# Every sixth weight slab of the experts has its low part made by GpSimd

## The chip, the cores and the metric

The kernel runs on one core of a Trainium2 chip. Its time is the device time of one execution in microseconds (us), the median of several runs. Lower is better. A core has TensorE (PE) for products, VectorE (DVE), ScalarE (ACT) and GpSimd (POOL) for work on elements, and a sync engine (SP) that here issues loads. Each engine runs its own instructions in the order written; semaphores order them against one another.

## What is computed

The reference sends 256 rows of width 1024 through two blocks. The first is a hybrid layer (four mixers, then a gated feed-forward). The second has a retention layer with a dense feed-forward and a Fourier layer with a mixture of eight experts, of which each row uses two. The change touches the experts alone:

```python
def moe_swiglu(h, w_router, w_gate, w_up, w_down):
    ...
    top_val, top_idx = lax.top_k(logits, TOP_K)      # TOP_K = 2
    ...
    for e in range(N_EXPERTS):                       # 8
        out = out + gates[:, e:e + 1] * swiglu(t, w_gate[e], w_up[e], w_down[e])

def swiglu(t, w_gate, w_up, w_down):
    return (jax.nn.silu(t @ w_gate) * (t @ w_up)) @ w_down
```

All is in float32. An expert's gate and up weights are 1024 x 3584, its down weights 3584 x 1024.

## The kernel before

**Two parts.** A product in full precision is made of three products of a shorter type (fp32r): each operand is split into a high part (the value rounded to that type) and a low part (what is left), and high x high, low x high and high x low are added up. Activations and weights are both split on the chip.

**Slabs.** All weights come as slabs of 128 partitions x 2048 elements, 1 MB each, 474 of them in one sequence: 138 for everything ahead of the experts (`MOE` = 138), then 42 for each of the eight experts (`PER_EXPERT` = 42, `END` = 474). A slab n passes four engines:

1. The sync queue (`sync_slabs`, L381) loads it into one of six raw buffers (`NRAW`). For slab n it first waits until the low part of slab n-6 has been made, since that reads the same raw buffer.
2. ScalarE (`scalar_split`, L956) waits for the load and for TensorE's end of slab n-3 (`slab_used`), and copies the raw slab into one of three high buffers, `w_hi` (L964).
3. VectorE (`vector_split`, L1327) waits for the high part (`split_hi`) and subtracts it from the raw slab into one of three low buffers, `w_lo` (L1333); this counts the semaphore `split_lo`.
4. TensorE (`tensor_slab`, L406) waits for `split_lo` and uses both parts.

**An expert** has seven tiles of 512 hidden columns. Its 42 slabs come in the order gate, gate, up, up for tile 0; then for each of tiles 1 to 6 gate, gate, up, up and two down slabs of the tile before; and last the two down slabs of tile 6. TensorE follows that order (`tensor_experts`, L877): `tensor_hidden` (products L839 to L841, one bank for the gate and one for the up projection), `tensor_turn_act` (L849, turns the activations of the tile before), `tensor_down` (L861 to L863). Between the gate and the up projection of tile 0 stands `tensor_give_back` (L871, L872), which sends the expert before back to its rows; behind the up projection of tile 0 the pick is turned (L898 to L900), which needs two columns that VectorE copies at L1871 (`gates_copied`); in tile 6 the rows of the next expert are gathered (L827).

**VectorE's order** in an expert is written out in `vector_experts` (L1852): the subtracts of slabs, two or more in a row, stand among its other work, `vector_give_back` (L1845), the copy of L1871, `vector_act` (silu times up, L1829), `vector_pick` (L1808, L1811), `vector_act_low` (low part of the activations, L1835), `vector_gathered` (L1818) and `ye_lo` (L1896).

**GpSimd** (`pool_program`, L391) issues three loads of constants, the last at about 702 us, and has no more work.

Of the kernel before, what the change touches and what calls it, by code (L numbers as in the profile page):

```python
# [7 lines left out]
F32 = mybir.dt.float32  # L8
# [4 lines left out]
ALU = mybir.AluOpType  # L13
# [23 lines left out]
NRAW = 6  # L37
# [70 lines left out]
MOE = FNET + KD // 2  # L108
PER_EXPERT = 6 * TILES
END = MOE + NE * PER_EXPERT  # L110
# [7 lines left out]
PARTS = {NORM1: 0, NORM2: 1, MIX0: 2, FFN0: 3}  # L118

SUM_BANK = (0, 4, 0, 4, 4)  # L120


class Signals:
# [172 lines left out]
def pair(a):  # L296
    return a.rearrange("p (c s) -> p c s", c=2)
# [83 lines left out]
def sync_slabs(k, sync, slabs, first):  # L381

    for n, source in enumerate(slabs, first):
        if n >= NRAW:
            sync.wait_ge(k.sem["split_lo"], n - NRAW + 1)
        out = k.raw_slab(n).rearrange("p (k n) -> p k n", k=source.shape[1])
        sync.dma_start(out, source).then_inc(k.raw_landed[n % NRAW], 16)

# [2 lines left out]
def pool_program(k, pool, staged):  # L391

    sem = k.sem
    pool.wait_ge(sem["x_landed1"], 16)
    pool.dma_start(k.stage[:, :], staged[0, :, :]).then_inc(sem["stage_landed"], 16)
    pool.wait_ge(sem["stage_landed"], 16)
    pool.wait_ge(sem["merged_lo"], 4)
    pool.dma_start(k.stage[:, :], staged[1, :, :]).then_inc(sem["stage_landed"], 16)
    pool.wait_ge(sem["stage_landed"], 32)
    pool.wait_ge(sem["x_added"], 12)  # L400
    pool.dma_start(k.stage[:, :], staged[2, :, :]).then_inc(sem["stage_landed"], 16)
    pool.wait_ge(sem["stage_landed"], 48)

def tensor_slab(k, pe):  # L406

    n = k.tensor_slab
    pe.wait_ge(k.sem["split_lo"], n + 1)
    k.tensor_slab += 1  # L410
    return k.hi_slab(n), k.lo_slab(n)


def stationary_pair(pe, out, w_hi, w_lo, x_hi, x_lo, start, stop, **kw):

    pe.matmul(out, w_hi, x_hi, start=start, stop=False, **kw)  # L416
    pe.matmul(out, w_hi, x_lo, start=False, stop=False, **kw)  # L417
    return pe.matmul(out, w_lo, x_hi, start=False, stop=stop, **kw)  # L418
# [9 lines left out]
def tensor_features(k, pe, bank):  # L428

    hi, lo = tensor_slab(k, pe)  # L430
    hi, lo = (a.rearrange("p (k n) -> p k n", k=KD) for a in (hi, lo))
    for c in range(2):
        out = k.ps[:, bank, c * S:(c + 1) * S]
        for i in range(KD):
            mm = stationary_pair(pe, out, hi[:, i, c * P:(c + 1) * P], lo[:, i, c * P:(c + 1) * P],
                                 k.ht_hi[:, i, :], k.ht_lo[:, i, :], i == 0, i == KD - 1)
    mm.then_inc(k.sem["slab_used"], 1)


def tensor_first_features(k, pe, bank, norm):  # L440

    hi, lo = tensor_slab(k, pe)
    hi, lo = (a.rearrange("p (k n) -> p k n", k=KD) for a in (hi, lo))
    clear_banks(k, pe, [bank])
    for i in range(0, KD, 2):
        for x, parts, ready in ((k.ht_hi, (hi, lo), "h_hi"), (k.ht_lo, (hi,), "h_lo")):
            pe.wait_ge(k.sem[ready], 4 * PARTS[norm] + i // 2 + 1)
            for c in range(2):
                for ii in (i, i + 1):
                    for w in parts:  # L450
                        mm = pe.matmul(k.ps[:, bank, c * S:(c + 1) * S], w[:, ii, c * P:(c + 1) * P], x[:, ii, :],  # L451
                                       start=False, stop=False, skip_group_check=True)
    mm.then_inc(k.sem["slab_used"], 1)
# [17 lines left out]
def tensor_sum(k, pe, r, i, y_hi, y_lo, last):  # L471

    hi, lo = tensor_slab(k, pe)
    hi, lo = (a.rearrange("p (k n) -> p k n", k=2) for a in (hi, lo))
    pairs = [(c, f) for c in range(2) for f in range(KD)] if not last else \
        [(c, 2 * b + f) for b in range(4) for c in range(2) for f in range(2)]
    for c, f in pairs:
        mm = stationary_pair(pe, k.ps[:, SUM_BANK[r] + f // 2, f % 2 * S:(f % 2 + 1) * S],
                             hi[:, c, f * P:(f + 1) * P], lo[:, c, f * P:(f + 1) * P],
                             y_hi[:, 2 * i + c, :], y_lo[:, 2 * i + c, :], False, False, skip_group_check=True)  # L480
        if last and c == 1 and f % 2 and f < KD - 1:
            mm.then_inc(k.sem["sum_done"], 1)
    mm.then_inc(k.sem["slab_used"], 1)
# [843 lines left out]
def vector_split(k, dve, end=MOE + NE * PER_EXPERT):  # L1327

    n = k.vector_slab
    if n >= end:  # L1330
        return
    dve.wait_ge(k.sem["split_hi"], n + 1)
    dve.tensor_tensor(k.lo_slab(n), k.raw_slab(n), k.hi_slab(n).bitcast(F32), ALU.subtract).then_inc(k.sem["split_lo"], 1)  # L1333
    k.vector_slab += 1
# [56 lines left out]
def vector_sum(k, dve, r, steps, norm):  # L1391

    sem = k.sem
    for i in range(steps - 1):
        vector_split(k, dve)
    for b in range(4):
        if b < 3:
            dve.wait_ge(sem["sum_done"], 3 * r + b + 1)
        else:
            dve.wait_ge(sem["slab_used"], LAST_ROWS[r] + 1)  # L1400
        c = slice(2 * b, 2 * b + 2)
        dve.tensor_tensor(k.xt[:, c, :], pair(k.ps[:, SUM_BANK[r] + b, :]), k.xt[:, c, :], ALU.add).then_inc(sem["x_added"], 1)
        if b >= 2:
            vector_add_square(k, dve, norm, b - 1)
    vector_add_square(k, dve, norm, 3)


def vector_start(k, dve):
# [8 lines left out]
    for b in range(1, 4):  # L1417
        vector_add_square(k, dve, NORM1, b)
    vector_split(k, dve)
    dve.wait_ge(sem["params_landed"], 16)  # L1420
    vector_norm(k, dve, NORM1)
    vector_split(k, dve)

    small = k.small
# [510 lines left out]
def build(nc, x, packed, lasting, staged, w_in, w_branch, w_o, w_gate_up, w_down, ret_w_in, ret_w_out,  # L1935
          dense_gate, dense_up, dense_down, fnet_w, moe_gate, moe_up, moe_down, out):
    with ExitStack() as ctx:
        k = Kernel(nc, ctx)
        expert_weights = expert_slabs(moe_gate, moe_up, moe_down)
        nc.scalar.dma_start(k.params[:, :], packed).then_inc(k.sem["params_landed"], 16)  # L1940
        sync_loads(k, nc.sync, x, lasting)
        sync_slabs(k, nc.sync, weight_slabs(w_in, w_branch, w_o, w_gate_up, w_down, ret_w_in, ret_w_out, dense_gate, dense_up,
                                            dense_down, fnet_w) + expert_weights, 0)
        pool_program(k, nc.gpsimd, staged)
        tensor_program(k, nc.tensor)
        scalar_program(k, nc.scalar)
        vector_program(k, nc.vector)
        assert k.tensor_slab == k.scalar_slab == k.vector_slab == END
        wait_for_result(k, nc, 0)
        most = nc.values_load(k.most[0:1, 0:1], min_val=0, max_val=S)  # L1950
        with nc.If(most > P):
            sync_slabs(k, nc.sync, expert_weights, END)
            for _ in range(2):
                scalar_split(k, nc.scalar, END + NE * PER_EXPERT)
                vector_split(k, nc.vector, END + NE * PER_EXPERT)
            tensor_experts(k, nc.tensor, 1)
            scalar_experts(k, nc.scalar, 1)
            vector_experts(k, nc.vector, 1)
            wait_for_result(k, nc, 1)
        tensor_finish(k, nc.tensor)  # L1960
        scalar_finish(k, nc.scalar)
        vector_finish(k, nc.vector)
        sync_finish(k, nc.sync, out)
# [55 lines left out]
```

## Time and profile before

| | us |
|---|---|
| median of 3 runs | 2060.82 |
| lowest and highest of them | 2059.54, 2061.84 |
| the profiled execution, its own time | 2061.13 |
| its span, first to last instruction | 2059.8 |
| TensorE busy in the span | 1967.3 |
| VectorE busy | 1425.6 |
| ScalarE busy | 1127.4 |
| GpSimd busy | 1.9 |

The experts run from about 990 to 2030 us. The durations read from the trace are those of the profiled execution. TensorE's products are pipelined, so that one starts 0.23 us after the other while each is drawn as 0.4 us long; its place in time is read from the starts. The loading of the stationary operand has rows of its own (PEld). A row of the timeline gives the start, the duration, the engine, the line and operation, what is written and read, and in brackets how long the engine stood idle before and what ended that.

### The profile page before, as it was taken

To read this page: it belongs to the slowest core of one execution; us is meant where nothing else is said; L and a number is where in the kernel's file an instruction comes from. 1 tells how busy PE (TensorE), PEld (TensorE's weight loads), DVE (VectorE), ACT (ScalarE), POOL (GpSimd) and SP (SyncE) were. 2 spreads that over 40 slices of the span, in tenths; PEclk is the share of its full clock that TensorE was granted. 3 is DMA by queue.
4 is the path that set the end of the run, shared out by engine and by line. 5 is a ranking of instruction groups with operands and counts; after the bars stand their busy time and mean duration, and the time that the engine had idled before them with its cause. 6 is when DMAs were issued, how large, how long until landed. Compare 5 with 4: busy or idle time off the path is not lost.

```text
span 2059.8 us, 27404 instructions
## 1 busy us (share of the span) xinstructions
PE 1967.3 (96%) x11940; PEld 1737.3 (84%) x11940; DVE 1425.6 (69%) x1144; ACT 1127.4 (55%) x871; POOL 1.9 (0%) x7
## 2 busy tenths in 40 slices
PE   7999999997999999998899999999999999999995
PEld 7999989997997899978788787887878878788784
DVE  5475755546556655444688888888888888888884
ACT  3365444434333444323476666776767667677673
POOL 0000000000000000000000000000000000000000
PEclk9999999998999999998899999999999999999998
DMA  8634545553552465532599998999989999899990
GB/s 272 184 103 143 189 158 187 179 190 117 184 185 87 142 197 184 185 102 82 179 366 331 340 366 302 366 331 328 366 300 366 339 334 366 300 362 342 335 363 35
DMA packets 261680, 503.94 MB, mean 245 GB/s; under 512 B 7728, under 2 KB 106160, under 8 KB 261552
## 3 DMA queue, kind: packets, MB, share of 16 engines
q1 hardware_dynamic: 260976, 499.62, 69.1%
q0 software_dynamic: 432, 2.36, 0.3%
q8 instruction: 97, 1.59, 0.3%
q14 instruction: 31, 0.25, 0.0%
q10 hardware_dynamic: 144, 0.12, 0.0%
HBM read 501.01 MB, written 1.05 MB: 244 GB/s over the span
## 4 chain that ended last, share of the span: by engine, by line
PE 90%; DVE 5%; ACT 3%; issue 2%; DMA 0%; SPq 0%; ACTq 0%; DVEq 0%
PE ps L416 12%; PE ps L418 12%; PE ps L417 11%; PE ps L839 10%; PE ps L840 10%; PE ps L841 9%; PE ps L861 4%; PE ps L862 4%; PE ps L863 4%; PE ps L827 2%; ACT w_hi L964 2%; PE ps L451 2%; PE ps L849 1%; DVE w_lo L1333 1%; PE ps L775 1%
## 5 line engine op out<-in xcount | busy, mean ns | idle before, releaser
L1333 DVE TENSOR_TENSOR w_lo<-raw,w_hi 128x2048 fp32r<-128x2048 f32 x474 | 1084.4, 2291 | 436.0 <-ACT w_hi L964 434.7
L964 ACT ACTIVATE w_hi<-raw 128x2048 fp32r<-128x2048 f32 x474 | 906.4, 1914 | 368.3 <-PE ps L841 153.2
L416 PE MATMUL ps<-ht_hi,w_hi 128*128 128x256 f32 x1344 | 381.5, 284 | 0.0
L417 PE MATMUL ps<-ht_lo,w_hi 128*128 128x256 f32 x1344 | 380.8, 283 | 0.0
L418 PE MATMUL ps<-ht_hi,w_lo 128*128 128x256 f32 x1344 | 380.7, 283 | 0.0
L839 PE MATMUL ps<-w_hi,xg_hi 128*128 128x512 f32 x896 | 362.4, 404 | 2.4 <-DVE xg_lo L1818 2.4
L840 PE MATMUL ps<-w_lo,xg_hi 128*128 128x512 f32 x896 | 356.1, 397 | 0.0
L841 PE MATMUL ps<-w_hi,xg_lo 128*128 128x512 f32 x896 | 354.3, 395 | 0.0
L416 PEld LDWEIGHTS ps<-ht_hi,w_hi 128*128 128x128 f32 x1344 | 258.3, 192 | 1.2 <-issue 1.0
L417 PEld LDWEIGHTS ps<-ht_lo,w_hi 128*128 128x128 f32 x1344 | 258.4, 192 | 0.0
L418 PEld LDWEIGHTS ps<-ht_hi,w_lo 128*128 128x128 f32 x1344 | 258.3, 192 | 0.0
L839 PEld LDWEIGHTS ps<-w_hi,xg_hi 128*128 128x128 f32 x896 | 169.6, 189 | 42.3 <-DVE xg_lo L1818 2.6
L841 PEld LDWEIGHTS ps<-w_hi,xg_lo 128*128 128x128 f32 x896 | 169.4, 189 | 41.9
L840 PEld LDWEIGHTS ps<-w_lo,xg_hi 128*128 128x128 f32 x896 | 169.7, 189 | 37.6
L861 PE MATMUL ps<-w_hi,a_hi 128*128 128x512 f32 x448 | 178.8, 399 | 0.7
L862 PE MATMUL ps<-w_lo,a_hi 128*128 128x512 f32 x448 | 177.2, 396 | 0.0
L863 PE MATMUL ps<-w_hi,a_lo 128*128 128x512 f32 x448 | 176.4, 394 | 0.0
L861 PEld LDWEIGHTS ps<-w_hi,a_hi 128*128 128x128 f32 x448 | 84.1, 188 | 24.1 <-DVE a_lo L1835 4.2
L863 PEld LDWEIGHTS ps<-w_hi,a_lo 128*128 128x128 f32 x448 | 84.1, 188 | 20.7
L862 PEld LDWEIGHTS ps<-w_lo,a_hi 128*128 128x128 f32 x448 | 84.1, 188 | 19.2
L416 PE MATMUL ps<-ff_hi,w_hi 128*128 128x256 f32 x352 | 98.8, 281 | 0.0
L417 PE MATMUL ps<-ff_lo,w_hi 128*128 128x256 f32 x352 | 98.5, 280 | 0.0
(322 smaller groups left out, 2176.9 us busy)
## 6 DMA issues: line engine op xcount, KB each, us to landing
raw<-in_moe_w_gate SPq DMA_DIRECT2D x112, 1024.0 KB, 5.4
raw<-in_moe_w_up SPq DMA_DIRECT2D x112, 1024.0 KB, 5.8
raw<-in_moe_w_down SPq DMA_DIRECT2D x112, 1024.0 KB, 5.6
raw<-in_w_in SPq DMA_DIRECT2D x28, 1024.0 KB, 5.5
raw<-in_ret_w_in SPq DMA_DIRECT2D x24, 1024.0 KB, 5.2
raw<-in_w_gate_up SPq DMA_DIRECT2D x22, 1024.0 KB, 5.1
raw<-in_w_down SPq DMA_DIRECT2D x11, 1024.0 KB, 5.0
raw<-in_dense_w_gate SPq DMA_DIRECT2D x11, 1024.0 KB, 5.4
```

What stands on the lines that cost most here:

```text
L416: pe.matmul(out, w_hi, x_hi, start=start, stop=False, **kw)
L417: pe.matmul(out, w_hi, x_lo, start=False, stop=False, **kw)
L418: return pe.matmul(out, w_lo, x_hi, start=False, stop=stop, **kw)
L451: mm = pe.matmul(k.ps[:, bank, c * S:(c + 1) * S], w[:, ii, c * P:(c + 1) * P], x[:, ii, :], start=False, stop=False, skip_group_check=True)
L839: pe.matmul(k.ps[:, bank, :], k.xg_hi[:, i, :], hi[:, c, :], start=i == 0, stop=False)
L840: pe.matmul(k.ps[:, bank, :], k.xg_hi[:, i, :], lo[:, c, :], start=False, stop=False)
L841: mm = pe.matmul(k.ps[:, bank, :], k.xg_lo[:, i, :], hi[:, c, :], start=False, stop=i == KD - 1)
L861: pe.matmul(out, a_hi[:, 2 * half + c, :], hi[:, c, w], start=False, stop=False, skip_group_check=True)
L862: pe.matmul(out, a_hi[:, 2 * half + c, :], lo[:, c, w], start=False, stop=False, skip_group_check=True)
L863: mm = pe.matmul(out, a_lo[:, 2 * half + c, :], hi[:, c, w], start=False, stop=False, skip_group_check=True)
L964: act.activation(k.hi_slab(n), k.raw_slab(n), ACT.Copy).then_inc(k.sem["split_hi"], 1)
L1333: dve.tensor_tensor(k.lo_slab(n), k.raw_slab(n), k.hi_slab(n).bitcast(F32), ALU.subtract).then_inc(k.sem["split_lo"], 1)
```

## The change

For slabs of the experts whose number leaves 5 when divided by six (`by_pool`), the subtract that makes the low part is taken out of VectorE's order and put into GpSimd's program, behind its three loads: 56 of 474. It counts a semaphore of its own, `split_lo_pool`. TensorE, ahead of a slab, and the sync queue, ahead of the load into a buffer, wait for the semaphore of the engine that made the slab's low part; `low_parts(n)` is the count of slabs up to n on the same engine. ScalarE's work is as it was. Lines of the changed kernel behind the new functions stand ten or more further down (L1333 is L1349 there).

```diff
+def by_pool(n):
+    return MOE <= n < END and n % 6 == 5
+
+def low_parts(n):
+    return sum(by_pool(m) == by_pool(n) for m in range(n + 1))
...
 def sync_slabs(k, sync, slabs, first):
     for n, source in enumerate(slabs, first):
         if n >= NRAW:
-            sync.wait_ge(k.sem["split_lo"], n - NRAW + 1)
+            sync.wait_ge(k.sem["split_lo_pool" if by_pool(n - NRAW) else "split_lo"], low_parts(n - NRAW))
...
     pool.wait_ge(sem["stage_landed"], 48)
+    for n in filter(by_pool, range(END)):
+        pool.wait_ge(sem["split_hi"], n + 1)
+        pool.tensor_tensor(k.lo_slab(n), k.raw_slab(n), k.hi_slab(n).bitcast(F32), ALU.subtract).then_inc(sem["split_lo_pool"], 1)
...
 def tensor_slab(k, pe):
     n = k.tensor_slab
-    pe.wait_ge(k.sem["split_lo"], n + 1)
+    pe.wait_ge(k.sem["split_lo_pool" if by_pool(n) else "split_lo"], low_parts(n))
...
 def vector_split(k, dve, end=MOE + NE * PER_EXPERT):
     n = k.vector_slab
     if n >= end:
         return
+    if by_pool(n):
+        k.vector_slab += 1
+        return
     dve.wait_ge(k.sem["split_hi"], n + 1)
```

**VectorE, a middle tile**, from one product of silu and up (`act`) to the next. Before:

```order
L1829 TENSOR_TENSOR act<-silu,ps 128x512
L1333 TENSOR_TENSOR w_lo<-raw,w_hi 128x2048 x4
L1835 TENSOR_TENSOR a_lo_128<-ps,a_hi_126 128x512
L1333 TENSOR_TENSOR w_lo<-raw,w_hi 128x2048 x2
L1829 TENSOR_TENSOR act<-silu,ps 128x512
```

After:

```order
L1845 TENSOR_TENSOR act<-silu,ps 128x512
L1349 TENSOR_TENSOR w_lo<-raw,w_hi 128x2048 x3
L1851 TENSOR_TENSOR a_lo_128<-ps,a_hi_126 128x512
L1349 TENSOR_TENSOR w_lo<-raw,w_hi 128x2048 x2
L1845 TENSOR_TENSOR act<-silu,ps 128x512
```

Of the four subtracts behind `act` the second, the gate's second half, is gone.

**VectorE, from the end of one expert into the next**, from the last low activations (`a_lo`) to the copy for the turning of the pick (`expert_columns<-gates_of`); `ye_lo` is the low part of the expert's output and `xt` the rows it is added to. Before:

```order
L1835 TENSOR_TENSOR a_lo_129<-ps,a_hi_127 128x512
L1333 TENSOR_TENSOR w_lo<-raw,w_hi 128x2048 x3
L1896 SCALAR_TENSOR_TENSOR ye_lo<-ps,slot_gate,ye_hi 128x1024
L1333 TENSOR_TENSOR w_lo<-raw,w_hi 128x2048 x2
L1845 TENSOR_TENSOR xt<-ps,xt 128x512 x4
L1333 TENSOR_TENSOR w_lo<-raw,w_hi 128x2048 x2
L1871 COPY expert_columns<-gates_of 128x2
```

After:

```order
L1851 TENSOR_TENSOR a_lo_129<-ps,a_hi_127 128x512
L1349 TENSOR_TENSOR w_lo<-raw,w_hi 128x2048 x2
L1912 SCALAR_TENSOR_TENSOR ye_lo<-ps,slot_gate,ye_hi 128x1024
L1349 TENSOR_TENSOR w_lo<-raw,w_hi 128x2048 x2
L1861 TENSOR_TENSOR xt<-ps,xt 128x512 x4
L1349 TENSOR_TENSOR w_lo<-raw,w_hi 128x2048
L1887 COPY expert_columns<-gates_of 128x2
```

Of the three behind `a_lo` the first is gone (the expert's last slab), and of the two ahead of the copy the second (position 5 of the next expert).

**GpSimd**, from its first load on, with the semaphores that it waits for. Before:

```order
L395 DMA stage<-in_staged 128x1536 [waits barrier_Pool_Activation_PE_DVE_SP_gather,x_landed1]
L398 DMA stage<-in_staged 128x1536 [waits merged_lo,stage_landed]
L401 DMA stage<-in_staged 128x1536 [waits x_added,stage_landed]
L1950 TENSOR_LOAD most_chosen [waits squares_summed,stage_landed]
L459 COMPARE_AND_BRANCH
```

After:

```order
L405 DMA stage<-in_staged 128x1536 [waits barrier_Pool_Activation_PE_DVE_SP_gather,x_landed1]
L408 DMA stage<-in_staged 128x1536 [waits merged_lo,stage_landed]
L411 DMA stage<-in_staged 128x1536 [waits x_added,stage_landed]
L415 ISA
L415 TENSOR_TENSOR w_lo<-raw,w_hi 128x2048 [waits split_hi,stage_landed]
L415 TENSOR_TENSOR w_lo<-raw,w_hi 128x2048 [waits split_hi] x55
L1966 TENSOR_LOAD most_chosen [waits squares_summed]
```

Behind the loads stand one instruction without a tile and the 56 subtracts.

## Rows read from the trace of the kernel before

**Rows 1.** The page: busy time and share by engine; TensorE's clock in 40 slices.

```profile
PE 1967.3 (96%) x11940; PEld 1737.3 (84%) x11940; DVE 1425.6 (69%) x1144; ACT 1127.4 (55%) x871; POOL 1.9 (0%) x7
PEclk9999999998999999998899999999999999999998
```

**Rows 2.** Busy time by stretch; last PEclk, DMA share, GB/s; second and last expert.

```profile
1237.00:1367.00 130.00, 128.24 (x593) 103.97 (x592) 109.21 (x66) 89.58 (x60) 0.00 (x0) 1.00 0.94 340
1885.00:2015.00 130.00, 128.25 (x592) 103.99 (x591) 109.19 (x66) 89.58 (x60) 0.00 (x0) 1.00 0.91 329
```

**Rows 3.** Waits, 990 to 2015 us (total, times, longest); SP's of one expert.

```profile
DVE w_lo L1333 <- ACT w_hi L964: 161.3, 217, 4.4
PE ps L898 <- DVE expert_columns L1871: 13.4, 8, 1.7
...
SPq L387 <- DVE w_lo L1333: 113.2, 42, 5.5
```

**Rows 4.** Timeline, a middle tile: the gate's second half and what follows.

```profile
1283.32 1.92 ACT L964 ACTIVATE w_hi<-raw 128x2048 fp32r<-128x2048 f32 x1 [0.88 <-PE ps L863]
1285.28 2.29 DVE L1333 TENSOR_TENSOR w_lo<-raw,w_hi 128x2048 fp32r<-128x2048 f32 x1 [0.51 <-ACT w_hi L964]
1288.07 2.29 DVE L1333 TENSOR_TENSOR w_lo<-raw,w_hi 128x2048 fp32r<-128x2048 f32 x1 [0.50 <-ACT w_hi L964]
1288.90 0.40 PE L840 MATMUL ps<-w_lo,xg_hi 128*128 128x512 f32 x1
...
1291.79 0.19 PEld L839 LDWEIGHTS ps<-w_hi,xg_hi 128*128 128x128 f32 x1
...
1300.56 1.92 ACT L964 ACTIVATE w_hi<-raw 128x2048 fp32r<-128x2048 f32 x1 [0.88 <-PE ps L863]
```

**Rows 5.** Timeline, an expert's positions 4 and 5, and the next expert's copy.

```profile
1262.59 2.28 DVE L1333 TENSOR_TENSOR w_lo<-raw,w_hi 128x2048 fp32r<-128x2048 f32 x1
1263.18 1.92 ACT L964 ACTIVATE w_hi<-raw 128x2048 fp32r<-128x2048 f32 x1 [2.35 <-PE ps L841]
1265.13 2.29 DVE L1333 TENSOR_TENSOR w_lo<-raw,w_hi 128x2048 fp32r<-128x2048 f32 x1 [0.27 <-ACT w_hi L964]
1267.34 0.16 DVE L1871 COPY expert_columns<-gates_of 128x2 f32<-128x2 f32 x1
1267.56 0.44 PE L898 MATMUL ps<-consts,pick 128*128 128x128 f32 x2 [1.67 <-DVE expert_columns L1871]
1271.66 0.39 PE L840 MATMUL ps<-w_lo,xg_hi 128*128 128x512 f32 x1
...
1396.73 0.16 DVE L1871 COPY expert_columns<-gates_of 128x2 f32<-128x2 f32 x1
```

**Rows 6.** Timeline, the end of an expert: positions 40 and 41.

```profile
1244.57 1.91 ACT L964 ACTIVATE w_hi<-raw 128x2048 fp32r<-128x2048 f32 x1
1246.18 0.68 DVE L1835 TENSOR_TENSOR a_lo<-ps,a_hi 128x512 fp32r<-128x512 f32 x1
1246.79 4.48 DVE L1333 TENSOR_TENSOR w_lo<-raw,w_hi 128x2048 fp32r<-128x2048 f32 x2
1247.26 0.39 PE L862 MATMUL ps<-w_lo,a_hi 128*128 128x512 f32 x1
1250.06 0.39 PE L862 MATMUL ps<-w_lo,a_hi 128*128 128x512 f32 x1
...
1252.39 0.19 PEld L839 LDWEIGHTS ps<-w_hi,xg_hi 128*128 128x128 f32 x1
```

**Rows 7.** Groups (busy us, mean ns): VectorE's subtracts in the experts; GpSimd's clears.

```profile
L1333 DVE TENSOR_TENSOR w_lo<-raw,w_hi 128x2048 fp32r<-128x2048 f32 x331 | 757.0, 2291 | 162.6 <-ACT w_hi L964 161.3
L1835 DVE TENSOR_TENSOR a_lo<-ps,a_hi 128x512 fp32r<-128x512 f32 x55 | 37.6, 683 | 0.0
...
L2002 POOL MEMSET const-float32-0.0<- 128x1 f32 x1 | 0.1, 99 | 0.2 <-issue 0.2
```

## The prediction

> **What bounds the kernel now.** I read the page's shares first, then the busy time expert by expert, then who waits for whom in the experts' stage, and last the instructions in order of time at the three kinds of place where a moved slab stands. TensorE is busy for 96% of the span and VectorE for 69% [rows 1]: taking work from VectorE pays only where TensorE waits for it. The change touches only the experts, from 990 us on. There each expert takes 129.4 us (the same copy stands at 1267.34 and at 1396.73 [rows 5]), and TensorE is busy for 128.24 of 130 us at full granted clock, VectorE for 109.2 [rows 2]. The reader is to see that TensorE sets the pace, and that what it waits for is one thing: 13.4 us in eight gaps of 1.7 us, one per expert, before the turning of the pick, for a small copy on VectorE (L1871) [rows 3]. VectorE itself waits 161.3 us for ScalarE's high parts, so it has time over [rows 3].
>
> The low part of a slab sits on a short chain. With three high and low buffers, ScalarE may make the high part of slab n only when TensorE is through with slab n-3; the low part follows; TensorE wants it two slabs later. In a middle tile [rows 4]: ScalarE makes the high part of the gate's second half from 1283.32 to 1285.24, VectorE the low part from 1285.28 to 1287.57, and TensorE's second product of that slab, which reads it, starts at 1288.90.
>
> **Where the wait would end.** What a late producer costs is read at a place where TensorE already waits for one: the low activations end at 1246.18 + 0.68 = 1246.86, and the second product behind that wait starts at 1247.26 [rows 6]. So the second product starts 0.40 us after the producer's end. In the middle tile an end up to 1288.90 - 0.40 = 1288.50 costs nothing: a subtract that starts at 1285.28 may last 3.22 us. VectorE's takes 2.29.
>
> **Which slabs move.** Slabs are counted from the first expert's first, and 42 is a multiple of six, so in each expert positions 5, 11, 17, 23, 29, 35 and 41 move: the gate's second half of tiles 1 to 6, and the last slab of the expert. That is 7 x 8 = 56 subtracts.
>
> **What one GpSimd subtract costs.** The trace has none: GpSimd does four clears of 0.10 us [rows 7] and three loads. The bounds come from VectorE's rows. From 128x512 to 128x2048 its subtract goes from 683 to 2291 ns [rows 7], so 1.05 ns for each further element, two inputs read at once, and little fixed cost. Lower end: GpSimd as fast, 2.29 us. Upper end: the two reads and the write one behind another, three passes, 6.87 us; that is also two passes behind a VectorE subtract that must end first. I take two passes, 4.58 us: two inputs that come one behind the other. It lies nearest to the row of the same instruction without being that row, and GpSimd has shown no cheaper form of it. For its start I take VectorE's, 0.04 us behind ScalarE's end.
>
> The Trainium skill (GPSIMD Engine Reference, section 3.1) gives a measured price for a two-input elementwise operation on 2048 fp32 elements: 4497 ns on GpSimd and 2293 ns on VectorE. The trace agrees on the second with 2291 ns; no row here shows the first. With 4.50 us the sum below would be 6.13 us per expert, about 2110 us.
>
> **The sum for one expert, at 4.58 us.**
> - Positions 11, 17, 23, 29, 35: the low part ends at 1285.28 + 4.58 = 1289.86, which is 1.36 us after 1288.50 [rows 4]. TensorE stands for 1.36 us, five times: +6.80. Nothing hides it, since TensorE has no other work in its order.
> - Position 41: the high part is ready at 1244.57 + 1.91 = 1246.48. VectorE comes to it only at 1246.79, GpSimd at once: 1246.52 + 4.58 = 1251.10, and the second product moves from 1250.06 to 1251.50 [rows 6]: +1.44.
> - Position 5: VectorE is freed of the subtract at 1265.13, behind which the copy of L1871 waits until 1267.34, and TensorE with it for 1.67 us [rows 5]. The copy can now follow the subtract that ends at 1264.87, while TensorE is still at work: -1.67. But everything behind moves forward too, and the moved slab's second product, at 1271.66, is then wanted at 1269.99; its low part ends at 1265.13 + 4.58 = 1269.71 and lets it start at 1270.11. Net: 1270.11 - 1271.66 = -1.55.
>
> Together 6.80 + 1.44 - 1.55 = 6.69 us per expert, 53.5 us for eight. The profiled execution took 2061.13 us (span 2059.8), 0.3 above the median of the three runs, so I add to it: 2061.1 + 53.5 = 2114.6.
>
> **What I cost at nothing, and its cover.** VectorE's 56 x 2.29 = 128 us of freed time: it waited already. Later slabs do not add to a gap, because what starts them is TensorE's own end of a slab, and that moves with the gap. The next low part on VectorE (1288.07, due at 1291.79) has 1.4 us over [rows 4]. If VectorE had to stand until GpSimd's end, it would end at 1289.86 + 2.29 = 1292.15 with TensorE due at 1291.79 + 1.36 = 1293.15; behind position 41, 1251.10 + 2.29 = 1253.39 against 1252.39 + 1.44 = 1253.83 [rows 6]. Both fit; the second only by 0.44 us, and any more would fall on TensorE once per expert. The sync queue now waits for GpSimd before it issues slab n+6, with the following loads queued behind: at most 2.3 us later. It waits for low parts for 113.2 of 130 us [rows 3], and the slab due six later is not touched by ScalarE before 1300.56 [rows 4], 13 us after its buffer came free. Behind GpSimd's subtract only its own next one is queued, 17 us on. The gaps of 1.67 us leave the granted clock at 1.00 [rows 2], so I add nothing for it.
>
> **The rivals.**
> 1. GpSimd is as fast as VectorE (2.29 us). Then only position 5 is left: 8 x -1.67 = -13.4, 2048 us. Faster if the subtract takes under 3.49 us: there six gaps (five of d - 3.22, one of d - 3.14) add up to 1.67. For it: nothing in the trace shows GpSimd slow. Against: an engine that has shown nothing of the kind would have to come within 1.2 us of VectorE's row, and every microsecond beyond falls on six positions while the gain is had at one.
> 2. Between, near 3.5 us: no change.
> 3. The upper end, 6.87 us: 5 x 3.65 + 3.73 at the six positions, and at position 5 1265.13 + 6.87 + 0.40 - 1271.66 = +0.74, so 22.7 per expert, 2243 us.
> 4. At position 5 GpSimd's subtract holds up the copy of L1871 instead of freeing it. The copy would run at 1269.71 instead of 1267.34, TensorE would lose 2.37 us there instead of winning 1.55: 3.92 x 8 = 31 on top, 2146 us. It decides by which starts first: the subtract ahead of the copy ends at 1264.87, the high part at 1265.10 [rows 5], so the copy is ahead by 0.2 us, and that is little.
>
> By the Trainium skill (SBUF — State Buffer, Who interferes with whom) VectorE and GpSimd share one pair of ports; a VectorE copy in a two-port mode, or an operation with two inputs in SBUF, and a reading GpSimd operation exclude each other for a whole instruction, and who issues first goes first. No row here shows it, since GpSimd computes nothing; it is rival 4 at the copy, and the standing of VectorE's next subtract that I found covered.
>
> **How the numbers follow.** Forecast (4.0 to 5.5 us, no hold-up at the copy): 0.73. By the same sum 4.0 us gives 2086 and 5.5 us gives 2166. Rival 4: 0.10. Rival 3: 0.08. Rival 1: 0.06. Rival 2: 0.03. The range 2085 to 2175 takes in the forecast's own and rival 4 and leaves out rivals 1 to 3, 0.17, and a little of the forecast's edges. Faster by over 0.2% 0.06, within 0.2% 0.03, slower 0.91; 0.2% (4 us) is about what a measurement of this kernel can tell from no change.
>
> **What would show it.** The waits of TensorE in the experts: a new one for GpSimd's low parts, 56 times, about 1.4 us at positions 11 to 35 and 41 and a tenth at 5, some 67 us in all, and the 13.4 us for L1871 gone. A GpSimd row of 56 subtracts near 4.6 us. VectorE busy for some 93 us per expert. Wrong: GpSimd's row under 3.5 us; VectorE's subtracts grown longer where they overlap; the wait for L1871 still there; or gaps also at slabs that did not move, which would mean that the cover of the next low part is gone.

## The result, and the profile after

The changed kernel takes **2112.26 us** (median of four runs, 2109.5 to 2120.07); the kernel before, run beside it, 2060.18 (four runs, 2057.61 to 2061.84). The ratio is 1.026 [1.0231, 1.0289]: slower by 52 us, where 2114.6 had been forecast. The profiled execution took 2111.84 us, with a span of 2110.5. All lines of the experts' code stand 13 to 16 lower in the file: L1333 is now L1349, the copy L1871 is L1887, the products L839 and L840 are L852 and L853, those of the second layer L861 and L862 are L874 and L875, the turning of the pick L898 is L911, and GpSimd's subtract is L415.

The page of after, its shares and GpSimd's subtracts (count | busy us, mean ns | idle before them and what ended it), against [rows 1, 7]:

```profile
PE 1973.5 (94%) x11940; PEld 1728.7 (82%) x11940; DVE 1402.0 (66%) x1088; ACT 1126.8 (53%) x871; POOL 259.9 (12%) x63
...
L415 POOL TENSOR_TENSOR w_lo<-raw,w_hi 128x2048 fp32r<-128x2048 f32 x56 | 257.9, 4605 | 1123.3 <-ACT w_hi L977 1123.3
```

The price on which everything hung is there: 56 subtracts on GpSimd at 4605 ns. TensorE's share fell although its busy time rose a little, so it waits more. For whom, its waits from 990 to 2075 us say (total, times, longest), against [rows 3]; PEld is the loading of its weights, and a gap stands in both:

```profile
DVE w_lo L1349 <- ACT w_hi L977: 231.8, 113, 4.4
...
PEld ps L852 <- POOL w_lo L415: 68.3, 48, 1.6
PE ps L852 <- POOL w_lo L415: 46.5, 41, 1.2
...
PEld ps L874 <- POOL w_lo L415: 11.5, 7, 1.6
...
PE ps L874 <- POOL w_lo L415: 8.5, 7, 1.2
```

The wait for the small copy, eight times 1.7 us, is gone. In its place stand waits for GpSimd's low parts. On the matmul side these are 40 of 1.2 us (positions 11 to 35), one of 0.2 us (position 5 of the first expert) and 7 of 1.2 us (position 41; the last expert's comes at 2077.8, behind the window). That is six per expert.

A middle tile of after, on the engines that take part (start, length), against [rows 4]:

```profile
1291.13 1.92 ACT L977 ACTIVATE w_hi<-raw 128x2048 fp32r<-128x2048 f32 x1 [0.88 <-PE ps L876]
1293.13 4.61 POOL L415 TENSOR_TENSOR w_lo<-raw,w_hi 128x2048 fp32r<-128x2048 f32 x1 [14.04 <-ACT w_hi L977]
1295.88 6.20 DVE L1349 TENSOR_TENSOR w_lo<-raw,w_hi 128x2048 fp32r<-128x2048 f32 x2 [3.31 <-ACT w_hi L977]
1297.79 0.50 PE L852 MATMUL ps<-w_hi,xg_hi 128*128 128x512 f32 x1 [1.16 <-POOL w_lo L415]
1298.13 0.39 PE L853 MATMUL ps<-w_lo,xg_hi 128*128 128x512 f32 x1
...
1311.78 4.61 POOL L415 TENSOR_TENSOR w_lo<-raw,w_hi 128x2048 fp32r<-128x2048 f32 x1 [14.05 <-ACT w_hi L977]
```

ScalarE's high part ends at 1293.05, GpSimd starts 0.08 us later and ends at 1297.74, and TensorE's second product (L853) starts at 1298.13, 0.39 us behind it. From one such subtract to the next, a tile, are 1311.78 - 1293.13 = 18.65 us. In the kernel before the same step is 1300.56 - 1283.32 = 17.24 [rows 4]. So a middle tile costs 1.41 us more. TensorE's row shows 1.16 of it as idle, since the product ahead of the gap is drawn 0.4 us long where the next would have followed after 0.23.

The head of an expert in after, against [rows 5]:

```profile
1271.87 2.28 DVE L1349 TENSOR_TENSOR w_lo<-raw,w_hi 128x2048 fp32r<-128x2048 f32 x1
...
1274.07 0.16 DVE L1887 COPY expert_columns<-gates_of 128x2 f32<-128x2 f32 x1
1274.48 4.61 POOL L415 TENSOR_TENSOR w_lo<-raw,w_hi 128x2048 fp32r<-128x2048 f32 x1 [15.52 <-ACT w_hi L977]
1275.02 0.38 PE L911 MATMUL ps<-consts,pick 128*128 128x128 f32 x2
1275.22 0.69 DVE L1845 TENSOR_TENSOR act<-silu,ps 128x512 f32<-128x512 f32 x1 [0.99 <-PE ps L854]
1275.83 3.28 DVE L1824 COPY expert_columns<-place_of 128x2 f32<-128x2 f32 x1
...
1279.47 0.40 PE L853 MATMUL ps<-w_lo,xg_hi 128*128 128x512 f32 x1
```

The copy L1887 now follows the subtract of position 4 at once, ends at 1274.23, and GpSimd begins 0.25 us later; L911 starts with no wait. The next small copy on VectorE (L1824, two elements a partition) starts by the trace at 1275.83 and ends at 1279.11, which is GpSimd's end (1279.09); in before it takes 0.17 us. The product of silu and up ahead of it (L1845) isn't held up: it reads one operand from SBUF, the memory of the slabs, and one from a bank that TensorE wrote (`ps`), and takes 0.69 us in the midst of GpSimd's subtract, as in all eight experts, against 0.68 elsewhere. TensorE's second product of the moved slab (L853) follows at 1279.47.

An expert from end to end, from the windows of after (busy us and instructions of PE, PEld, DVE, ACT, POOL; then PEclk, DMA share, GB/s), against [rows 2], where the stretch is 130 us for an expert of 129.39:

```profile
1254.00:1390.50 136.50, 129.27 (x590) 103.07 (x589) 106.56 (x61) 89.56 (x61) 32.24 (x7) 1.00 0.91 323
```

TensorE is busy for nearly what it was (129.27 against 128.24 us) and the clock is full. TensorE is idle for 7.2 us of the stretch, where it was idle for 1.8.

**Where the time went.** Measured from ScalarE's high part ahead of the first expert to the turning of the last block's output, the timelines of before and then of after:

```profile
988.74 1.90 ACT L964 ACTIVATE w_hi<-raw 128x2048 fp32r<-128x2048 f32 x1
...
2052.96 3.54 PE L939 MATMUL ps<-consts,xt 128*128 128x128 f32 x16 [3.32 <-DVE xt L1383]
```

```profile
985.35 1.90 ACT L977 ACTIVATE w_hi<-raw 128x2048 fp32r<-128x2048 f32 x1
...
2103.54 3.68 PE L952 MATMUL ps<-consts,xt 128*128 128x128 f32 x16 [3.32 <-DVE xt L1399]
```

The experts took 1064.22 us and take 1118.19: **+53.97**, where the sum said 53.5. The two profiled executions differ by 50.7, since the one of after came to the experts 3.4 us earlier, in a stretch in which the programs are the same.

### The profile page after: what moved, and what is told of

It reads as the page before. It is cut to its first block, busy times and chain, and to the rows that moved or that the text cites. A ratio compares the mean times of both kernels' runs of the same rounds, so it can differ in the third digit from the quotient of the medians.

```text
span 2110.5 us, 27406 instructions
## 1 busy us (share of the span) xinstructions
PE 1973.5 (94%) x11940; PEld 1728.7 (82%) x11940; DVE 1402.0 (66%) x1088; ACT 1126.8 (53%) x871; POOL 259.9 (12%) x63
## 4 chain that ended last, share of the span: by engine, by line
PE 74%; POOL 12%; ACT 7%; DVE 5%; issue 1%; DMA 0%; ACTq 0%; SPq 0%; DVEq 0%; POOLq 0%
POOL w_lo L415 12%; PE ps L429 11%; PE ps L431 11%; PE ps L430 11%; PE ps L852 8%; PE ps L853 7%; PE ps L854 7%; ACT w_hi L977 6%; PE ps L874 3%; PE ps L875 2%; PE ps L876 2%; PE ps L840 2%; PE ps L862 1%; PE ps L788 1%; PE ps L464 1%
## 5 line engine op out<-in xcount | busy, mean ns | idle before, releaser
L1349 DVE TENSOR_TENSOR w_lo<-raw,w_hi 128x2048 fp32r<-128x2048 f32 x418 | 1034.8, 2488 | 504.0 <-ACT w_hi L977 502.5
L852 PE MATMUL ps<-w_hi,xg_hi 128*128 128x512 f32 x896 | 365.3, 408 | 49.8 <-POOL w_lo L415 46.5
L415 POOL TENSOR_TENSOR w_lo<-raw,w_hi 128x2048 fp32r<-128x2048 f32 x56 | 257.9, 4605 | 1123.3 <-ACT w_hi L977 1123.3
L853 PE MATMUL ps<-w_lo,xg_hi 128*128 128x512 f32 x896 | 355.6, 397 | 0.0
L852 PEld LDWEIGHTS ps<-w_hi,xg_hi 128*128 128x128 f32 x896 | 168.8, 188 | 108.3 <-POOL w_lo L415 68.3
L853 PEld LDWEIGHTS ps<-w_lo,xg_hi 128*128 128x128 f32 x896 | 169.1, 189 | 35.3
L874 PE MATMUL ps<-w_hi,a_hi 128*128 128x512 f32 x448 | 179.2, 400 | 10.4 <-POOL w_lo L415 9.7
L875 PE MATMUL ps<-w_lo,a_hi 128*128 128x512 f32 x448 | 178.1, 398 | 0.0
L874 PEld LDWEIGHTS ps<-w_hi,a_hi 128*128 128x128 f32 x448 | 84.1, 188 | 37.7 <-POOL w_lo L415 13.2
L875 PEld LDWEIGHTS ps<-w_lo,a_hi 128*128 128x128 f32 x448 | 84.1, 188 | 18.5
```

The costliest lines, as they stand in the source:

```text
L415: pool.tensor_tensor(k.lo_slab(n), k.raw_slab(n), k.hi_slab(n).bitcast(F32), ALU.subtract).then_inc(sem["split_lo_pool"], 1)
L852: pe.matmul(k.ps[:, bank, :], k.xg_hi[:, i, :], hi[:, c, :], start=i == 0, stop=False)
L853: pe.matmul(k.ps[:, bank, :], k.xg_hi[:, i, :], lo[:, c, :], start=False, stop=False)
L874: pe.matmul(out, a_hi[:, 2 * half + c, :], hi[:, c, w], start=False, stop=False, skip_group_check=True)
L875: pe.matmul(out, a_hi[:, 2 * half + c, :], lo[:, c, w], start=False, stop=False, skip_group_check=True)
```

## The experiments

The theory is the sum of the prediction: at six positions per expert the subtract is longer than the cover of the chain, at one the copy is freed, and nothing else. The rivals that the result leaves are three. The moved subtract could cost by what GpSimd does to VectorE and not by its own length. The gain at position 5 could be a gain of order that needs no GpSimd. And the gaps could have a price in clock that happened to cancel. "Period" is the time from one expert's copy (L1871 or its counterpart) to the next: 129.39 us in before (five of seven; the other two are treated below), 136.47 in after.

**The two parts apart.** First position 5 alone, then the six others alone:

```
-    return MOE <= n < END and n % 6 == 5
+    return MOE <= n < END and (n - MOE) % PER_EXPERT == 5
```

> Of the changed kernel only position 5 of each expert stays on GpSimd (8 subtracts of 56); the other six positions are VectorE's again. Theory A (each position pays or wins by itself: a subtract that lasts 4.6 us costs TensorE what it lasts beyond 3.2 us, and at position 5 it frees the copy of L1871): the changed kernel's trace has 1.49 us less between positions 5 and 11 than before, so 8 x -1.49 = -12 us, about 2048 us, faster than before by 0.6%; TensorE's wait for the copy gone, eight waits of some 0.2 us for GpSimd. Rival B (the loss comes from GpSimd and VectorE standing for one another, which happens at position 5 too, where the copy of the next pick took 3.3 us instead of 0.17): no gain, 2060 us or more.

Measured: 2047.83 us against 2060.86, ratio 0.9941 [0.9926, 0.9956]. The period is 127.90, so -1.49 per expert; the expert in the windows:

```profile
1261.00:1388.90 127.90, 127.67 (x590) 103.50 (x589) 109.85 (x67) 89.57 (x61) 4.60 (x1) 1.00 0.95 345
```

TensorE's matmuls wait for GpSimd for 0.7 us in all, and no wait for the copy is listed.

```
-    return MOE <= n < END and n % 6 == 5
+    return MOE <= n < END and n % 6 == 5 and (n - MOE) % PER_EXPERT != 5
```

> The complement: GpSimd has positions 11 to 41, 48 subtracts; position 5 is VectorE's. Theory A: five tiles with 1.41 us more and the last position with 1.50 us more, 8.55 us per expert, 68 us: about 2128 us, and with the run of position 5 alone it adds up to the changed kernel (68 - 12 = 56 in the experts). TensorE's wait for the copy of L1871 is back at 13.4 us. Rival B: the same sign, but no adding up: position 5 would take its part of the loss, so less than the changed kernel's 2112 us.

Measured: 2137.48 us, ratio 1.0376 [1.036, 1.0392], some 9 us more than expected. The profiled execution took 2130.88 us at a granted clock of 0.974 over the whole execution, the three others 2137.39 to 2141.51 us at 0.966 to 0.969. So a lower clock goes with the longer times; where it fell no trace shows. TensorE's waits from 990 to 2110 us:

```profile
PE ps L852 <- POOL w_lo L415: 46.2, 40, 1.2
...
PE ps L911 <- DVE expert_columns L1887: 13.4, 8, 1.7
...
PE ps L874 <- POOL w_lo L415: 9.6, 8, 1.2
```

The six gaps are as in after, and the old gap for the copy is back beside them. The period is 137.94, so +8.55, in four of the seven; in the other three it is 139.5. The parts add up: 8.55 - 1.49 = 7.06, and after has 136.47 - 129.39 = 7.08. What the three long periods are is read from the kernel before, below.

**Does the gain at position 5 need GpSimd?** The kernel before, with the two lines of the copy set ahead of the pair of subtracts that they followed, and no work on GpSimd:

```
         vector_give_back(k, dve, e + run)
+        order.wait()
+        dve.tensor_copy(k.columns[:, 4:4 + TT], ...)
         for _ in range(2):
             vector_split(k, dve, end)
-        order.wait()
-        dve.tensor_copy(k.columns[:, 4:4 + TT], ...)
```

> The kernel before, with nothing on GpSimd, but the copy of L1871 stands ahead of the two subtracts of positions 4 and 5 in VectorE's order instead of behind them. If position 5 wins because of the order alone: the eight gaps of 1.67 us go, 8 x -1.67 = -13 us, about 2047 us, as much as GpSimd wins there or a little more, since no 4.6 us subtract follows. If it wins because VectorE is relieved of 2.3 us of work: VectorE has as much to do as before, and the time stays near 2060 us.

Measured: 2041.7 us, ratio 0.9901 [0.9886, 0.9917]: faster than with GpSimd at that place (2047.83), and faster than the 2047 expected. The expert in the windows:

```profile
1258.80:1386.30 127.50, 127.41 (x590) 103.58 (x589) 109.11 (x67) 89.57 (x60) 0.00 (x0) 1.00 0.95 346
```

The period is 127.49: -1.90 per expert, 15.2 us for eight. That is 0.2 more than the gap of 1.67 us, and 0.4 more than with GpSimd, whose subtract ends 2.3 us later there. Some 19 us were won (2060.86 - 2041.7), 4 more than that; 3 of these 4 are clock. In the kernel before, the gap at 1396 us and the windows behind it (PEclk is third from the end), ahead of them the windows behind the same gap one expert earlier:

```profile
1396.95 0.44 PE L898 MATMUL ps<-consts,pick 128*128 128x128 f32 x2 [1.67 <-DVE expert_columns L1871]
```

```profile
1268.00:1272.00 4.00, 4.00 (x21) 3.21 (x21) 2.09 (x5) 2.56 (x4) 0.00 (x0) 1.00 1.02 381
1398.00:1400.00 2.00, 2.00 (x6) 1.53 (x5) 0.54 (x3) 2.00 (x3) 0.00 (x0) 0.50 1.05 399
1400.00:1402.00 2.00, 2.00 (x9) 1.58 (x8) 1.84 (x1) 0.13 (x1) 0.00 (x0) 0.78 0.70 265
```

Behind two of the eight gaps, those at 1007 and 1396 us, the granted clock falls to 0.50, the lower of the two levels (1.2 of 2.4 GHz), and those two periods (copies at 1007.04 and 1137.96, and at 1396.73 and 1527.69) are 130.92 and 130.96 instead of 129.39: 1.55 us each, 3.1 in all. Behind the other six of the same length it stays at 1.00. The three long periods of the six positions alone are the same thing, 139.5 - 137.94 = 1.56 us each, and they stand behind the same gap.

**Is it the length alone?** The same length at the same six positions on VectorE, which makes those low parts twice (first into a place that nothing reads), with nothing on GpSimd:

```
+    if MOE <= n < END and n % 6 == 5 and (n - MOE) % PER_EXPERT != 5:
+        k.vector_order.wait()
+        k.vector_order.done(dve.tensor_tensor(flat(k.ht_lo), ...same inputs..., ALU.subtract))
```

> The kernel before, nothing on GpSimd; at the six positions 11 to 41 VectorE makes the subtract twice, the first time into an unused tile, so that the low part is ready some 4.5 us after VectorE begins instead of 2.3. If TensorE pays for the duration alone, whoever makes the part: 4.5 + 0.07 - 3.22 = 1.35 us five times and 1.7 at position 41, with the wait for the copy of L1871 as before, 8 x 8.4 = 67: about 2128 us, near the 2137 us that the same six positions took on GpSimd. If the cost is GpSimd's own (its port, its semaphore): VectorE has 109.2 + 6 x 2.2 = 122 of 129 us busy and few gaps, well under 2100 us.

Measured: 2128.47 us against 2060.39, ratio 1.0327 [1.0308, 1.0345]. A middle tile, and TensorE's waits from 990 to 2110 us:

```profile
1306.76 2.29 DVE L1335 TENSOR_TENSOR ht_lo<-raw,w_hi 128x2048 fp32r<-128x2048 f32 x1 [0.51 <-ACT w_hi L964]
1308.97 2.29 DVE L1336 TENSOR_TENSOR w_lo<-raw,w_hi 128x2048 fp32r<-128x2048 f32 x1
1311.31 0.51 PE L839 MATMUL ps<-w_hi,xg_hi 128*128 128x512 f32 x1 [1.00 <-DVE w_lo L1336]
...
1325.26 2.29 DVE L1335 TENSOR_TENSOR ht_lo<-raw,w_hi 128x2048 fp32r<-128x2048 f32 x1 [0.51 <-ACT w_hi L964]
```

```profile
PE ps L839 <- DVE w_lo L1336: 39.9, 40, 1.0
PE ps L898 <- DVE expert_columns L1874: 13.4, 8, 1.7
...
PE ps L861 <- DVE w_lo L1336: 10.7, 8, 1.3
```

A producer of 2.29 + 2.21 = 4.50 us makes gaps of 1.0 us at five of the same six places and of 1.3 us at position 41, and the kernel takes what was expected of length alone. A middle tile takes 1325.26 - 1306.76 = 18.50 us, 1.26 more than in before, where GpSimd's takes 1.41 more. The 0.15 between them is GpSimd's longer subtract (4.61 against 4.50) and its later start (0.08 us behind ScalarE against 0.04), so nothing is left here for a cost of GpSimd's own.

The other way round, GpSimd at those positions and at position 5 with a shorter operation (a copy of the raw slab, one input; the low part is left out for these slabs):

```
-        pool.tensor_tensor(k.lo_slab(n), k.raw_slab(n), k.hi_slab(n).bitcast(F32), ALU.subtract)...
+        pool.tensor_copy(k.lo_slab(n), k.raw_slab(n))...
```

> The changed kernel with GpSimd's subtract of two inputs replaced by a copy of the raw slab, one input (the high part is not taken off, so the low parts of these 56 slabs are not the reference's). If GpSimd's 4.6 us are two inputs that come one behind the other (the value chosen in the prediction): the copy takes some 2.3 us, the gaps at the six positions vanish, position 5 keeps its gain of 1.9 us per expert, about 2042 us. If GpSimd takes its time per element whatever it reads: 4.6 us and 2112 us.

```profile
L415 POOL CAST w_lo<-raw 128x2048 fp32r<-128x2048 f32 x56 | 106.3, 1898 | 1201.8 <-ACT w_hi L977 1201.8
```

Measured: 2043.03 us, ratio 0.9909 [0.9891, 0.9927]; the period is 127.49, the same as with the copy moved. So a GpSimd operation at these seven positions costs nothing if it takes 1.9 us, and six gaps if it takes 4.6. It is the length that costs. The subtract of two inputs takes 4605 ns and the copy of one 1898; how much of the difference is the second input and how much the other operation isn't shown, since the run changes both.

**What if the copy comes second?** This is rival 4 of the prediction, made to happen: the changed kernel, with VectorE's copy held until ScalarE has made the high part of position 5, and behind a clear that lets GpSimd start first:

```
+        dve.wait_ge(sem["split_hi"], slab + 6)
+        dve.memset(k.sq[:, 0, :], 0.0)
         order.wait()
         dve.tensor_copy(k.columns[:, 4:4 + TT], ...)
```

> The changed kernel, and ahead of the copy of L1871 VectorE waits for the high part of position 5 (which also starts GpSimd) and clears 256 elements of an unused tile (some 0.27 us), so that GpSimd's subtract starts before the copy of two elements. If GpSimd's subtract holds up a VectorE copy until it ends (rival 4 of the prediction): the copy lasts some 4 us, TensorE waits for it near 4 us in each expert instead of not at all, 8 x 3.9 = 31 us on top of 2112: about 2143 us. If the two engines do not hold each other up at so small a copy: it costs the 0.3 us of the clearing at most, 2112 to 2115 us.

Measured: 2165.98 us, ratio 1.0506 [1.049, 1.0522]. The place, and the wait that it makes (the third row's bracket gives the idle time before it, as the fence behind gives the sum over the eight experts, from 990 to 2120 us):

```profile
1292.37 4.51 POOL L415 TENSOR_TENSOR w_lo<-raw,w_hi 128x2048 fp32r<-128x2048 f32 x1 [15.53 <-ACT w_hi L977]
1292.60 4.31 DVE L1889 COPY expert_columns<-gates_of 128x2 f32<-128x2 f32 x1
1296.96 0.29 PEld L911 LDWEIGHTS ps<-consts,pick 128*128 128x128 f32 x2 [4.32 <-DVE expert_columns L1889]
```

```profile
PE ps L911 <- DVE expert_columns L1889: 31.1, 8, 3.9
```

A copy of two elements a partition, which takes 0.16 us alone, stands behind GpSimd's subtract and lasts 4.31 us, until that ends. So the hold-up is real and a question of who starts first; in after the copy was ahead, by 0.25 us. The time is 23 us above what was expected, since each of these gaps of 3.9 us was followed by the lower clock:

```profile
1297.00:1299.00 2.00, 2.00 (x9) 1.63 (x10) 0.64 (x3) 0.67 (x3) 0.00 (x0) 0.50 0.53 89
```

The clock stays low for some 7 us in seven experts, and for some 3 in the one whose gap ends at 1583.4. The periods are 141.74 (that one) to 143.29, in the mean 142.76, 6.3 above after. With 3.9 us for the gap some 2.4 are left for the clock; this last is what remains, not a measurement of its own.

**Can the length be covered?** The chain has 3.2 us because there are three high and low buffers. With a fourth of each (a place that is free in the experts; the edit to the low buffers is like that to the high ones), the copy ahead as above, ScalarE may start a slab earlier. First with VectorE alone, as a control, then with the change:

```
     def hi_slab(self, n):
-        return self.w_hi[:, n % NSPLIT, :]
+        j = n % NSPLIT if n < MOE else (n - MOE) % 4
+        return self.w_hi[:, j, :] if j < NSPLIT else flat(self.ht_hi)
...
-        act.wait_ge(k.sem["slab_used"], n - NSPLIT + 1)
+        act.wait_ge(k.sem["slab_used"], n - (NSPLIT if n < MOE + NSPLIT else 4) + 1)
```

> The control of the run with four buffers: the kernel before with four high and low buffers in the experts and the copy of L1871 first, all subtracts on VectorE. TensorE sets the pace there, with nothing left to wait for but eight waits of 0.5 us for the low activations: 2042 us as with the copy alone, at best 4 us less.

> The changed kernel with four high and low buffers in the experts instead of three (the fourth lies in the tiles of ht_hi and ht_lo, which the experts do not use), so ScalarE may make a high part 2.8 us earlier; and the copy of L1871 stands ahead of the subtract of position 4, as in the run of the copy alone. If the only cost is that 4.6 us do not fit into the 3.2 that three buffers leave: 6.0 us are left, all gaps for GpSimd vanish, and the time is that of the copy alone, about 2042 us. If the holding up of VectorE costs something of its own (its next subtract stood for 1.9 us in the changed kernel): above the same buffers without GpSimd, by 10 us or more.

Measured: the control 2040.34 us, ratio 0.9907 [0.9892, 0.9923]; with GpSimd 2084.37, ratio 1.0113 [1.0097, 1.0128], 44 us above the control (40 between the profiled executions; the period is 132.13 against 127.21, 4.92 more). TensorE still waits for GpSimd, by the matmuls' rows 0.4 us five times per expert and 1.5 us at position 41. So the length that the subtract has alone isn't all once VectorE's work lies beside it. GpSimd's subtracts into the three old buffers (the other 28, into the fourth, take 6138 ns), and one place of the kernel with GpSimd:

```profile
L417 POOL TENSOR_TENSOR w_lo<-raw,w_hi 128x2048 fp32r<-128x2048 f32 x28 | 170.5, 6089 | 644.1 <-ACT w_hi L979 644.1
```

```profile
1283.70 2.29 DVE L1351 TENSOR_TENSOR w_lo<-raw,w_hi 128x2048 fp32r<-128x2048 f32 x1
1284.14 6.34 POOL L417 TENSOR_TENSOR ht_lo<-raw,ht_hi 128x2048 fp32r<-128x2048 f32 x1 [11.52 <-ACT ht_hi L979]
1286.62 8.21 DVE L1351 TENSOR_TENSOR w_lo<-raw,w_hi 128x2048 fp32r<-128x2048 f32 x2 [0.63 <-ACT w_hi L979]
```

ScalarE is now ahead, so GpSimd is released while VectorE still subtracts. It starts at 1284.14, but ends 4.49 us after VectorE's end (1285.99): nearly its own length, counted from there. Then VectorE's next subtract, which starts by the trace at 1286.62, stands until 1290.48. That one and the one behind it take 8.21 us, where two in a row take 4.48 [rows 6]. The fourth buffer lets GpSimd start earlier, but into VectorE's turn.

The last kernel asks whether only operations with two inputs exclude each other. It makes, in the kernel with four buffers, two copies with one input on GpSimd instead of the subtract (the low part of these slabs is left out):

```
-        pool.tensor_tensor(k.lo_slab(n), k.raw_slab(n), k.hi_slab(n).bitcast(F32), ALU.subtract)...
+        pool.tensor_copy(spare[:, :], k.raw_slab(n))...
+        ...
+        pool.tensor_copy(k.lo_slab(n), k.raw_slab(n))...
```

> The run with four buffers and the copy of L1871 first, but GpSimd's subtract of two inputs replaced by two copies of the raw slab with one input each, one behind the other (1.9 us each as measured), the first into an unused tile (the high part is not taken off, so the low parts of these 56 slabs are not the reference's). GpSimd starts them while a VectorE subtract runs, as its subtract did there. If what held the engines up is that both read two inputs: the copies last 1.9 us each, VectorE's subtracts 2.29, GpSimd is through in 3.9 of the 6.0 us, 2040 us as without GpSimd. If any GpSimd reading holds up a VectorE subtract and the other way: GpSimd's first copy lasts up to 3.8 us, VectorE's subtracts next to them up to 4 us, 2060 us or more.

```profile
1304.30 2.29 DVE L1354 TENSOR_TENSOR w_lo<-raw,w_hi 128x2048 fp32r<-128x2048 f32 x1
1304.73 3.62 POOL L418 COPY spare<-raw 128x2048 f32<-128x2048 f32 x1 [12.22 <-ACT ht_hi L982]
1307.23 7.16 DVE L1354 TENSOR_TENSOR w_lo<-raw,w_hi 128x2048 fp32r<-128x2048 f32 x2 [0.64 <-ACT w_hi L982]
1308.42 3.83 POOL L420 CAST ht_lo<-raw 128x2048 fp32r<-128x2048 f32 x1
1312.31 0.50 PE L857 MATMUL ps<-ht_hi,xg_hi 128*128 128x512 f32 x1 [1.53 <-POOL ht_lo L420]
```

Measured: 2148.98 us, ratio 1.0416 [1.0381, 1.045]. Copies that take 1.90 us alone take 3.62 and 3.83 here: the engines take turns, VectorE to 1306.59, GpSimd to 1308.35 (1.76 later), VectorE's 2.29 until some 1310.5, GpSimd's second copy to 1312.25. One input on GpSimd's side is enough to be shut out. Not all of the lost time is this: at position 41 the gap is 2.7 us in seven experts, and the clock fell to 0.50 behind each of these.

## Why the prediction came out right

The forecast was 53.5 us for the experts and 2114.6 us; the experts measure 53.97 by the timelines and the kernel 2112.26. The mechanism was right at every one of the seven positions; that the total came within 0.5 us is luck in part, as two errors of 3 us cancelled. Step by step:

- **What bounds the kernel**: right. Every kernel here moves with TensorE's waits and its clock, and VectorE's freed time was worth nothing: VectorE has 56 subtracts less in after, and only the copy that came free at position 5 paid.
- **One GpSimd subtract at 4.58 us**: 4.605. The value, two passes, was right, but the reason given for it was not: with one input GpSimd takes 1.90 us, less than VectorE's subtract, and with two 4.6, more than twice that. The experiment with one input shows it. So it isn't a pass of 2.29 us for each input, and that the value came out owes something to luck. The page that the prediction cites (the Trainium skill, GPSIMD Engine Reference, section 3.1) had 4497 ns; this trace has 4605, 2.4% more.
- **Cover of 3.22 us in a middle tile**: 1.36 foreseen, 1.41 measured (18.65 against 17.24). GpSimd starts 0.08 us behind ScalarE, not 0.04, and takes 0.02 more. A producer of 4.50 us on VectorE costs 1.26, so it is the length that costs there.
- **Position 41**: 1.44 foreseen. In after the subtract of position 5 starts 1274.48 - 1254.36 = 20.12 us behind that of position 41; in before it is 1265.13 - 1246.52 = 18.61 (the second being the start that GpSimd would have had): 1.51 more. Position 41 from the timeline of after:

```profile
1254.36 4.59 POOL L415 TENSOR_TENSOR w_lo<-raw,w_hi 128x2048 fp32r<-128x2048 f32 x1 [18.48 <-ACT w_hi L977]
1259.01 0.50 PE L874 MATMUL ps<-w_hi,a_hi 128*128 128x512 f32 x1 [1.21 <-POOL w_lo L415]
```

- **Position 5**: -1.55 foreseen; in after the subtract of the next tile follows it by 1293.13 - 1274.48 = 18.65 us, in before by 1285.28 - 1265.13 = 20.15: -1.50, and the kernel with that position alone gives -1.49. Sum by measurement: 5 x 1.41 + 1.51 - 1.50 = 7.06 against the period's 7.08.
- **"The gaps of 1.67 us leave the granted clock at 1.00, I add nothing"**: this step failed. It was read from two experts [rows 2]; two of the other six show 0.50 behind the gap, and 3.1 us went with the gaps when they went. The new gaps, 1.2 us by the matmuls' rows, left the clock at 1.00 in all eight experts. Without this the forecast would have been 50.4; the terms above are together 0.37 per expert (3.0 us) larger than foreseen, and the two cancel. 8 x 7.08 = 56.6, less 3.1, is 53.5 of the 53.97 measured.
- **VectorE's next subtract has room to stand until GpSimd's end**: right, and it does stand. In the middle tile it starts by the trace at 1295.88 and can end only some 2.3 us behind 1297.74; no wait of TensorE for it stands in the list. The Trainium skill (SBUF — State Buffer, Who interferes with whom) has a VectorE copy in a two-port mode, or a VectorE operation with two inputs in SBUF, and a reading GpSimd operation exclude each other for a whole instruction, the first to issue going first. The trace agrees, with 4.31 us for a copy of two elements and 6.34 us for a GpSimd subtract issued into VectorE's; in which mode that copy ran no row shows.
- **Rival 4** (the copy held up) didn't occur, by a lead of 0.25 us where 0.2 had been read. Where it was made to occur, its price was 54 us instead of 31, since the clock fell too: the gap was near what the prediction implies (1.67 + 2.37 = 4.04 us; 3.9 measured), the term for the clock was missing again.
- **What would show it**: GpSimd's row, the new waits and the vanished one came as said. Up to 2075 us the waits for GpSimd sum to 55.0 us by the matmuls and 79.8 by the weight loads, around the 67 named. VectorE was expected busy for 93 us per expert and shows 106.56. The reason is that an instruction that stands counts as busy: the mean subtract in the experts goes from 2291 to 2588 ns, and the copy L1824 from 0.17 to 3.29 us, in the groups of after from 990 us on:

```profile
L1349 DVE TENSOR_TENSOR w_lo<-raw,w_hi 128x2048 fp32r<-128x2048 f32 x277 | 712.1, 2588 | 233.2 <-ACT w_hi L977 231.8
...
L1824 DVE COPY expert_columns<-place_of 128x2 f32<-128x2 f32 x8 | 26.3, 3290 | 0.0
```

With that a sign did show that the prediction had put under "wrong": VectorE's subtracts grown longer where they overlap. It was no sign against the forecast, since the prediction itself had covered the standing of the next subtract, and TensorE waits for none of them.

What stays open: why the same gap of 1.67 us is followed by the lower clock in two experts and not in six. Every kernel here that has the gap shows it in some experts only (two of eight in before, four of eight each with the six positions alone and with VectorE's subtract made twice), and nothing was tried on it. Also open is why GpSimd's subtract takes 2.7 us more than its copy.

## What to carry to other kernels

Work moved to an idle engine has to fit the cover of the chain it stands on, not the idle time of the engine: here 3.2 us, and an operation of 4.6 us cost 1.4 to 1.5 us at six of its seven places, where one of 1.9 us cost nothing. Before moving work, look at what the busy engine's order holds up behind it: the only gain of the change was that a small copy came one subtract earlier, and setting it there by hand gave 2041.7 us (ratio 0.9901) with nothing on GpSimd. Where a GpSimd operation would overlap a VectorE subtract of two operands in SBUF, or a VectorE copy there, count the two as one queue, even where GpSimd reads one input or VectorE copies two elements; VectorE's product with an operand from a bank of TensorE's ran beside GpSimd's subtract at its usual 0.69 us.

## What the runs showed of the hardware

- GpSimd takes 1898 ns for a copy of 128x2048 with one input and 4605 ns for a subtract with two; VectorE's subtract takes 2291.
- VectorE's subtracts and copies in SBUF and GpSimd's operations take turns by whole instructions, both ways: a copy of 0.16 us on VectorE lasted 4.31 us, a GpSimd copy of 1.90 us lasted 3.62. VectorE's product of an operand in SBUF and one in a bank of TensorE's was not held up (0.69 us beside GpSimd's subtract, 0.68 elsewhere). The profile writes the standing to the busy time of the one that stands.
- TensorE's clock fell to 0.50 behind two of eight gaps of 1.67 us, at 1.55 us each, and behind all eight gaps of 3.9 us, at some 2.4 us each. So a gap of 1.67 us can cost nearly twice its length, and a mean clock of 1.00 over one or two experts doesn't show it.
